# Roots turned one step later, a fold of sums moved by a tile, and K's chain moved ahead at the prologue's end

**Trace summary.** The page is one execution under the profiler, slowest core; times in us unless marked ns, Lnnn a source line. Parts: engine busy times, 40 slices in busy tenths (PEclk is TensorE's granted clock), DMA queues, the critical chain, the costliest instruction groups (busy, mean ns, idle before and its releaser), DMA issues.

```text
span 638.6 us, 11402 instructions; the slowest of 8 cores (627.2 to 638.6 us)
## 1 busy us (share of the span) xinstructions
PE 582.7 (91%) x4276; PEld 551.2 (86%) x4276; DVE 390.1 (61%) x672; ACT 317.5 (50%) x594; POOL 297.2 (47%) x315
## 2 busy tenths in 40 slices
PE   6999974889898997889899979998999999999994
PEld 6999954779797987879799868898899999999994
DVE  3575242365646555689966799686666776564442
ACT  5665136344435344455544575463676667634440
POOL 3239023342323142554745466766598889800110
PEclk9897796889899999999999999799999999999998
DMA  7749425531605252422402312376388676416502
GB/s 180 224 116 253 135 77 140 147 100 48 145 24 131 67 132 67 110 73 68 99 2 63 116 56 67 99 193 207 110 256 249 185 238 191 132 32 205 185 34 66
DMA packets 37190, 80.21 MB, mean 126 GB/s; under 512 B 6800, under 2 KB 15376, under 8 KB 37008
## 3 DMA queue, kind: packets, MB, share of 16 engines
q1 hardware_dynamic: 37136, 79.49, 44.7%
HBM read 68.45 MB, written 1.05 MB: 109 GB/s over the span
## 4 chain that ended last, share of the span: by engine, by line
PE 68%; DVE 14%; issue 7%; ACT 5%; DMA 2%; POOL 2%; SPq 2%; DVEq 0%; POOLq 0%; ACTq 0%
PE proj L192 10%; PE proj L193 9%; PE proj L194 9%; PE turned L192 6%; PE turned L193 6%; PE turned L194 6%; PE z L192 3%; PE z L193 3%; PE z L194 3%; DVE keep L1311 2%; PE misc L1724 2%; PE z L1762 2%; PE turned L1781 2%; PE z L1768 1%; DVE keep L1309 1%
## 5 line engine op out<-in xcount | busy, mean ns | idle before, releaser
L893 POOL TENSOR_TENSOR up_lo<-up_raw,up_hi 128x1024 fp32r<-128x1024 f32 x28 | 68.1, 2440 | 20.7 <-ACT up_hi L1163 20.3
L192 PE MATMUL proj<-x_hi,wk_hi 128*128 128x256 f32 x256 | 75.7, 296 | 0.0
L193 PE MATMUL proj<-x_lo,wk_hi 128*128 128x256 f32 x256 | 73.9, 289 | 0.0
L194 PE MATMUL proj<-x_hi,wk_lo 128*128 128x256 f32 x256 | 73.8, 288 | 0.0
L738 POOL TENSOR_TENSOR x_lo<-x_raw,x_hi 128x512 fp32r<-128x512 f32 x36 | 47.4, 1321 | 52.2 <-ACT x_hi L940 52.1
L993 ACT ACTIVATE keep<-z 128x512 f32<-128x512 f32 (+1 forms) x56 | 31.6, 565 | 71.5 <-PE z L1762 48.8
L1311 DVE TENSOR_TENSOR_SCAN keep<-keep,here 128x256 f32<-128x256 f32 x64 | 54.6, 873 | 8.5 <-ACT keep L993 8.5
L768 POOL COPY carry<-keep 128x2 f32<-128x2 f32 (+1 forms) x56 | 11.5, 206 | 92.0 <-DVE keep L1311 52.2
L192 PEld LDWEIGHTS proj<-x_hi,wk_hi 128*128 128x128 f32 x256 | 50.6, 198 | 0.2
L193 PEld LDWEIGHTS proj<-x_lo,wk_hi 128*128 128x128 f32 x256 | 50.7, 198 | 0.0
L194 PEld LDWEIGHTS proj<-x_hi,wk_lo 128*128 128x128 f32 x256 | 50.5, 197 | 0.0
(11 more groups left out here) (315 smaller groups left out, 1952.4 us busy)
## 6 DMA issues: line engine op xcount, KB each, us to landing
up_raw<-in_w_up SPq DMA_DIRECT2D x30, 512.0 KB, 6.0
wd_raw<-in_w_down SPq DMA_DIRECT2D x16, 704.0 KB, 5.5
w_raw<-in_w_first SPq DMA_DIRECT2D x36, 256.0 KB, 5.2
x_raw<-in_x_tiles SPq DMA_DIRECT2D x32, 256.0 KB, 3.3
k_t<-k_tmp SPq DMA_DIRECT2D x64, 128.0 KB, 2.4
x_tok<-in_x_tokens SPq DMA_DIRECT2D x14, 512.0 KB, 4.5
up_raw_more<-in_w_up SPq DMA_DIRECT2D x14, 512.0 KB, 4.4
wo_raw<-in_w_o SPq DMA_DIRECT2D x8, 512.0 KB, 3.9
```

The costliest lines, as they stand in the source:

```text
L192: pe.matmul(out, sh, mh, start=first and i == 0, stop=False)
L193: pe.matmul(out, sh, ml, start=False, stop=False)
L194: mm = pe.matmul(out, sl, mh, start=False, stop=last and i == n - 1)
L893: pool.tensor_tensor(m["up_lo"][:, i % 4], up_raw(i).rearrange("p (k f) -> p k f", k=KD), m["up_hi"][:, i % 4].bitcast(F32), ALU.subtract) ...
```

**Timings so far.**

| | us |
|---|---|
| median of 3 runs | 641.84 |
| lowest, highest | 640.86, 651.72 |
| the profiled execution | 640.36 |
| span of its slowest core | 638.6 |
| PE busy | 582.7 (91%) |
| DVE, ACT, POOL busy | 390.1, 317.5, 297.2 |
| PE busy in 92 to 104 us | 0.01 of 12.00 |
| PE's waits for the spread, in turn | 2.3 (tile 6), 2.1, 2.6, 2.6, 2.5, 1.9, 2.1 |
| start of the halo scores of tiles 6, 5, 4, 3 | 141.51, 176.51, 211.20, 244.63 |
| DVE busy in 240 to 260 us (tile 4) | 11.05 of 20.00 |
| DVE busy in 280 to 310 us (tile 3) | 27.32 of 30.00 |

**Reference program.**

```python
h = rmsnorm(x, norm1_g[l])                 # x (1, 2048, 1024), all float32
proj = h @ w_in[l]                         # u, v, q, k, v, p
...
z = einsum('bhtd,bhsd->bhts', qb, k) * (HEAD_DIM ** -0.5)    # 8 heads of 64
mask = (s_idx[None, :] < t_idx[:, None])[None, None]
log_1m = jnp.where(mask, jax.nn.log_sigmoid(-z), 0.0)
tail = lax.cumsum(log_1m, axis=3, reverse=True) - log_1m
att = jnp.where(mask, jnp.exp(jax.nn.log_sigmoid(z) + tail), 0.0)
out = einsum('bhts,bhsd->bhtd', att, v)
...
y = rmsnorm(concatenate([y_a, y_b, y_c]), mix_norm_g[l])
x = x + y @ w_o[l]
x = x + conv_gated_ffn(rmsnorm(x, norm2_g[l]), ...)
return rmsnorm(x, final_g)
```

**Patch.**

- The turn of the roots of tiles 5 to 0, and the copy behind it, stand one unit later in the loop (two behind the spread).
- `fold_y` works on the two heads of a unit of tile 4, one unit after their last sum there, and then clears the lower columns; `add_y` in tile 3 is the same addition as in the others.
- At the prologue's end: the sums and the turn of the roots of tile 7 stand at k = 2 and k = 6 of K's projection (before: k = 4 of K's and k = 1 of V's); the spread stands behind one weight block of V, K's two scalings two blocks earlier; K's high part, low part and move stand ahead of quarters 1 to 3 of x of tile 6 on ScalarE and GpSimd, ahead of quarter 3 on the DMA queue, and the second high part ahead of V's last two weight blocks.

```diff
--- before.py
+++ after.py
@@ -158,6 +158,11 @@
 def weighed_in_bank(n):
 
     return UNITS[n][0] >= HALF
+
+
+def turn_step(X):
+
+    return FIRST[X + 2] + mean_step(X) + 3
 
 
 def last_step(n):
@@ -621,8 +626,8 @@
             load_x(NT - 2, 1)
             move_k(0)
             load_x(NT - 2, 2)
+            move_k(1)
             load_x(NT - 2, 3)
-            move_k(1)
             load_tokens(NT - 2, 0)
             sp.dma_start(m["sgu_g"][:], io["sgu_g"].to_broadcast([P, 256])).then_inc(sgug_loaded, 16)
             for n, src in (("g2", "g2"), ("g_mix", "g_mix"), ("g_final", "g_final"), ("conv", "conv"), ("pool_scale", "pool_scale")):
@@ -834,12 +839,11 @@
                     subtract_token()
                     inverse_rms(X_PREV)
             inverse_rms(NT - 1)
+            low_k(0)
             low_x(NT - 2, 0)
-            low_x(NT - 2, 1)
-            low_k(0)
-            low_x(NT - 2, 2)
-            low_x(NT - 2, 3)
             low_k(1)
+            for q in range(1, XQ):
+                low_x(NT - 2, q)
             bring_carry(0)
             bring_carry(1)
 
@@ -1052,16 +1056,17 @@
             for w in range(W_K + 4, W_V + 2):
                 high_w(w)
             keep_rms(NT - 1)
-            for w in range(W_V + 2, W_V + 6):
+            for w in range(W_V + 2, W_V + 4):
+                high_w(w)
+            high_k(0)
+            for w in range(W_V + 4, W_V + 6):
                 high_w(w)
             high_x(NT - 2, 0)
-            high_x(NT - 2, 1)
-            high_k(0)
-            high_w(W_V + 6)
-            high_w(W_V + 7)
-            high_x(NT - 2, 2)
-            high_x(NT - 2, 3)
             high_k(1)
+            for w in range(W_V + 6, W_END):
+                high_w(w)
+            for q in range(1, XQ):
+                high_x(NT - 2, q)
             act.wait_ge(taken, len(EXTRAS) + 2)
             act.activation(m["u"][:], m["u"][:], ACT.Gelu).then_inc(u_gelu, 1)
             act.activation(m["v"][:], m["v"][:], ACT.Gelu).then_inc(v_gelu, 1)
@@ -1125,8 +1130,9 @@
                         square_tokens(X, b)
                 if n == 0:
                     square_tokens(NT - 2, 1)
-                if X is not None and s == mean_step(X) + 2:
-                    keep_rms(X)
+                for Y in range(NT - 2):
+                    if n == turn_step(Y):
+                        keep_rms(Y)
                 if step == 5:
                     scale_c()
                 if step == 6:
@@ -1331,27 +1337,26 @@
                     dve.tensor_tensor(m["att_halo"][:, 1], turned[r % 2][:, 0:BPT * HALO_ROWS].rearrange("p (c q) -> p c q", c=BPT),
                                       m["att_halo"][:, 0].bitcast(F32), ALU.subtract).then_inc(att_split, 1)
 
-            def fold_y(i):
-
-                r, h = SUMS[i]
-                dve.wait_ge(y_added, sum_index(HALF, h) + 1)
-                dve.tensor_tensor(m["y_sb"][:, h, BW:TOK], m["y_sb"][:, h, BW:TOK], m["y_sb"][:, h, 0:BW], ALU.add).then_inc(y_folded, 1)
+            def fold_y(heads):
+
+                pair = heads[0] // 2
+                for h in heads:
+                    dve.wait_ge(y_added, sum_index(HALF, h) + 1)
+                    dve.tensor_tensor(m["y_sb"][:, h, BW:TOK], m["y_sb"][:, h, BW:TOK], m["y_sb"][:, h, 0:BW], ALU.add).then_inc(y_folded, 1)
+                dve.wait_ge(y_folded, 3 * pair + 2)
+                dve.memset(m["y_sb"][:, heads[0]:heads[0] + 2, 0:BW], 0.0).then_inc(y_folded, 1)
 
             def add_y(i):
 
                 r, h = SUMS[i]
                 T = UNITS[r][0]
-                if T == HALF - 1:
-                    fold_y(i)
                 dve.wait_ge(av_done, i + 1)
                 y_h = m["y_sb"][:, h]
                 if T == NT - 1:
                     dve.tensor_copy(y_h, y_acc[:, 0:TOK]).then_inc(y_added, 1)
-                elif T == HALF - 1:
-                    dve.wait_ge(y_folded, h + 1)
-                    dve.tensor_copy(y_h[:, 0:BW], y_acc[:, 0:BW])
-                    dve.tensor_tensor(y_h[:, BW:TOK], y_h[:, BW:TOK], y_acc[:, BW:TOK], ALU.add).then_inc(y_added, 1)
                 else:
+                    if T == HALF - 1:
+                        dve.wait_ge(y_folded, 3 * (h // 2) + 3)
                     dve.wait_ge(y_added, sum_index(T + 1, h) + 1)
                     dve.tensor_tensor(y_h, y_h, y_acc[:, 0:TOK], ALU.add).then_inc(y_added, 1)
 
@@ -1412,18 +1417,19 @@
             for w in range(W_K, W_K + 4):
                 low_w(w)
             take("v", 1)
-            for w in range(W_K + 4, W_K + 6):
+            for w in range(W_K + 4, W_V):
                 low_w(w)
             mean_rms(NT - 1)
-            low_w(W_K + 6)
-            low_w(W_K + 7)
+            low_w(W_V)
             spread_rms(NT - 1)
-            for w in range(W_V, W_V + 6):
+            for w in range(W_V + 1, W_V + 4):
                 low_w(w)
             scale_k(0)
+            low_w(W_V + 4)
+            low_w(W_V + 5)
+            scale_k(1)
             low_w(W_V + 6)
             low_w(W_V + 7)
-            scale_k(1)
             dve.wait_ge(q_halo_zero, 1)
             dve.wait_ge(q_moved, 32)
             for a in range(2):
@@ -1523,6 +1529,9 @@
                     low_att(n - TURN_LAG)
                 if len(sums) > 1:
                     add_y(sums[1])
+                folded = n - AV_LAG - 1
+                if 0 <= folded < NU and UNITS[folded][0] == HALF and UNITS[folded][1]:
+                    fold_y(UNITS[folded][1])
                 if n == 0:
                     square_means_v()
                 if n == 2:
@@ -1858,8 +1867,10 @@
             for k in range(KD):
                 pe.wait_ge(w_split, W_K + k + 1)
                 pe.wait_ge(xlo_done, 2 * XQ + k // KQ + 1)
-                if k == 4:
+                if k == 2:
                     sum_x(NT - 1)
+                if k == 6:
+                    turn_rms(NT - 1)
                 for j in range(4):
                     if k == 0 and j % 2 == 0:
                         pe.wait_ge(taken, j // 2 + 1)
@@ -1871,8 +1882,6 @@
                         mm.then_inc(job_done, 1)
             for k in range(KD):
                 pe.wait_ge(w_split, W_V + k + 1)
-                if k == 1:
-                    turn_rms(NT - 1)
                 for b in range(BPT):
                     if k == 0:
                         if b == 0:
@@ -1985,9 +1994,9 @@
                     turn(n - TURN_LAG)
                 if n == 1:
                     turn_rms(NT - 2)
-                X, s = x_step(n)
-                if X is not None and s == mean_step(X) + 2:
-                    turn_rms(X)
+                for X in range(NT - 2):
+                    if n == turn_step(X):
+                        turn_rms(X)
                 halves = half_jobs(n)
                 if halves:
                     project(*halves[0])
```

**Effect.** Faster: a run takes 4.4% less time than it did.

The changed kernel takes 613.67 us in the median of 4 runs; the kernel before, on the same chip, takes 641.71 us (4 runs). The ratio is 0.9559, with a 95% interval of 0.9531 to 0.9587: 28 us faster, 4.4%. That is outside the range of 619 to 635 us, on the fast side. The profiled execution took 614.08 us, its slowest core 612.4 us.

What follows compares the result with a forecast made beforehand. TensorE, busy for 91% of the span, was taken to bound the kernel. Gains of 9 (turn), 3 (fold) and 3 (prologue) sum to 15 us, from 641.8 to 627 us; range 619 to 635 us.

Steps and rivals of the forecast that it cites:

- the turn: In the loop: six TensorE waits for the spread, 13.7 us in all, should end; two thirds counted, 9 us.
- the fold: Tile 3: folds ahead of every sum, TensorE waiting 3.0 us; moving them to half-idle tile 4 gains 3 us.
- the prologue: Prologue's end, TensorE still for 12.01 us: K lands some 7 us earlier, gap partly reopens; gain 3 us.
- The other side: V's projection starved, late x quarters delaying the first projection, loop falling back on VectorE: 655 us; chance of slower 0.03.

**Why the prediction was wrong.**

The prediction named the right places and the right sign, and put the time at 627 us; 613.67 us was measured. Its sum was 9 + 3 + 3 = 15 us, for the turn, the fold and the prologue. Each part alone gave 20.1, 1.4 and 5.0 us (the ratio times 638.79 us), which makes 26.5 of the 28 us; the intervals reach 1.3 to 2.4 us to either side, so nothing shows that the parts help or hinder one another.

**The later turn: 9 us predicted, 20.1 measured. This is the step that failed, and it is the main cause of the outcome.** With the turn of the roots and the copy behind it put one unit later, and nothing else changed, the kernel took 618.99 us for 638.79 (ratio 0.9685, 0.9647 to 0.9722). The six waits of TensorE for the spread of the roots, 13.7 us, were read rightly, and all six are gone. Two things were wrong.

- The prediction took off a third, "since VectorE and ScalarE have used these gaps to catch up". In tiles 6 to 4 they had nothing to catch up: without the waits TensorE is busy in 10.00 of 10 us there, and each tile takes 30.7 us in place of 33.4 us, the whole wait and 0.2 us. Even in tiles 3 and 2, where VectorE was busy for 85 to 97% of the time from 280 to 310 us, 81.5 us (on core 4, where the clock didn't fall in them) became 78.2 us, 3.3 of the 4.0 us of waits. A wait on the engine that bounds a stage should have been counted in full.
- It took no account of the clock. Behind 27 of these 48 waits (six on each of eight cores; on the slowest they lasted 1.9 to 2.6 us), the granted clock stood at its lower level for a stretch, which cost 1.7 us each time: tiles of 35.0 us (clock 0.83 in the 10 us around the wait) beside tiles of 33.4 us (clock 1.00) with the same wait. It could have been read before: windows of 10 us on the kernel before show 0.83 at 170 to 180 and 200 to 210 us. When idle matmul slots in the same wait were filled with 1.1 us of empty transposes, the turn coming no earlier, the falls in tiles 6 to 4 were gone, each of these tiles took 33.4 us, and the kernel was 4.1 us faster (ratio 0.9936, 0.9910 to 0.9962). On core 3 four of the six waits had such a fall behind them: 13.7 + 4 x 1.7 = 20.5 us, against the 20.1 us measured for the later turn alone. The other cores had two to five, so this sum can't be trusted to more than 2 or 3 us.

The Trainium skill, page "TensorE: Matmul & The Clock Gate", section "HAM oscillation — how this bites in real kernels", describes this pattern: in a loop that waits for a DMA between bursts of matmuls, about 3 to 5 us each time, the clock goes back to half in the wait, and the next burst starts slow, in every turn of the loop. The trace agrees in kind, with 0.83 around two of the three waits in tiles 6 to 4 and 1.00 once they are filled or gone. It differs in that waits of 2.06 to 2.56 us were enough, and that the clock fell behind some of them only.

**The prologue: 3 us predicted, 5.0 measured** (interval 3.4 to 6.6). The mechanism held: K lands earlier, and the gap opens again. The scores came 9.7 us earlier in the full change, not 7, and without the 12.01 us of standing still right before them. The second token load moved from 107.77 to 103.21, 4.6 us and not 3, and TensorE waited 3.99 us for the roots that are made from it, where it had waited 2.33 us. So a part of the gain was given back, and the size was a little low. On top of the later turn the gain shows in the mean of the cores and not on each: tile 6 starts at 128.7 us in the mean of the eight cores with the whole change and at 133.1 with the later turn alone, but on core 3 at 131.1 and 130.9 (one execution of each).

**The fold: 3 us predicted, 1.4 measured** (interval 0.1 to 2.7). Two things were wrong here. The 3.0 us of waits for the sums, which the prediction put down to the folds, are not the folds': they ended at 252.30 and 258.33 us, the first fold started at 273.8 us, and they are still there in the kernel after (1.52 and 1.53 us). And the folds don't run in tile 4. The window from 240 to 260 us, in which VectorE was busy for 11.05 of 20.00 us before, is for the most part tile 3, whose scores start at 244.63 us, and the folds now run from 236.9 to 253.9 us with tile 3 lasting from 223.0 to 265.1 us. VectorE is busy there for 12.21 of the 14 us from 236 to 250 us, and TensorE has two more waits for sums, 0.60 and 1.13 us, ending at 242.20 and 255.68 us. So beside the later turn alone the whole change takes 42.1 us in tile 3 for 40.2, and 36.2 us in tile 2 for 38.0: 78.2 us for both tiles either way, on core 3. On top of the later turn the fold gave nothing there. Moved alone it gave its 1.4 us, probably by the clock: the waits for the spread in tiles 3 and 2 fell from 1.89 and 2.10 us to 1.60 and 1.61 us, and behind these two waits, sixteen on the eight cores, the clock fell once, where it had fallen ten times in the kernel before. No run tests this by itself.

**The other side** (V starved of weights, 655 us): V's projection did wait, 1.92 us for its weights up to 89.85, and the clock fell behind that wait too (0.88 in the 14 us from 80 to 94 us), but the scores it precedes came 9.7 us early all the same.

**What to carry to other kernels.**

Where the bounding engine is busy from end to end between its waits, count each of its waits in full, and do not discount for engines that are half idle; then look at the granted clock around each wait, since a wait of 2.5 us here cost 4.3 us whenever the clock fell behind it. A small result that goes through three engines (a spread, a turn, a copy) should be used two steps behind its maker, not one, if its maker does it last in a step. And when a stretch is brought forward, look for the next thing that does not come with it: here it was a load that could start only when ScalarE had worked off its queue.

**What the runs showed of the hardware.**

The clock fell behind waits of 2.06 to 2.56 us on core 3 of the kernel before, not behind all of them: it fell behind those that ended at 116.01, 136.73, 171.74, 206.68 and 317.55, and not behind those at 241.44 and 278.13, though the fifth in time was as long as the third (2.55 us). Other cores had falls behind waits of 1.88 and 1.89 us. Which waits have one differs from core to core of one execution. Two waits of 1.52 and 1.53 us, 6.0 us apart, were enough on some cores: with the gaps filled in part all eight cores have them at the start of tile 3, and on six of them the clock then fell and the tile took 43.6 us, on the other two it didn't and the tile took 42.1 us. In the kernel before it fell there on two of the eight. Whether filling the earlier waits moved falls to this place, or chance did, one execution of each doesn't tell.

So the same tile takes 33.4 or 35.0 us on cores whose work is the same. They differ in span, 627.2 to 638.6 us before and 605.4 to 612.4 us after, for this reason and because their first scores start at different times (99.0 to 106.0 us before, 91.0 to 95.4 us after). Once the waits were gone, tiles 6 to 4 took the same 91.9 us on each of the eight cores, where before they took 101.6 to 103.2 us.
